# Expert products as three fp32r products, with the weights split on VectorE and x1 kept in DRAM

## Chip, cores and metric

One core of a Trainium2 chip runs the kernel. The metric is the device time of that core in microseconds; the time before is the median of three runs.

## What is computed

One encoder layer over 2048 tokens of width 1024: adaptive modulation, a mixing layer of two attention groups, and a mixture of 32 experts. The change is in the expert part and in the tensor `x1` (the layer's input plus the mixing layer), which is needed again at the very end:

```python
x = x + gt_a * rms_norm(mixed, g_post_attn[l])          # x1
h = rms_norm(x, g_pre_ffn[l]) * (1.0 + sc_f) + sh_f
...
def expert_block(args):                                  # 128 rows of one expert
    xb, e = args
    a = xb @ w_gate[e]                                   # 1024 x 512
    u = xb @ w_up[e]                                     # 1024 x 512
    return (jax.nn.silu(a) * u) @ w_down[e]              # 512 x 1024
...
x = x + gt_f * rms_norm(y, g_post_ffn[l])
```

Each token goes to two of the eight experts of one group, so 4096 rows are dealt to 32 experts and each expert's rows are padded to blocks of 128. With the inputs of the reference (the router worked out from them) 18 experts have one block, 13 have two and one has three: 47 blocks. In the order of the experts 0 to 31 the numbers of blocks are 1 1 1 1 2 1 1 1, 2 2 1 1 2 2 1 1, 1 1 2 1 2 1 1 1, 2 2 2 3 2 2 1 2.

## The kernel before

The program runs in stages with a barrier between them: `modulate`, `split`, `project`, `attend` (twice), `merge`, `route`, `experts`, `combine`. Engines work from their own streams of instructions and meet through semaphores that the code raises and awaits by hand; nothing is scheduled by a tool, so the written order is the order.

`merge` (tiles of 128 tokens) multiplies the mixed heads by `w_out`, forms `x1` in SBUF, normalises it to `h2`, stores `h2` in DRAM and computes the router's logits. It already does its product as three fp32r products of high and low parts. `route` finds each token's experts and builds tables on VectorE: the row ids of each block and, for each block, the slot of its weights.

`experts` (line 1481) is a loop over the 47 blocks. Its weights `t.weights` have two slots of 6 MB, one for even and one for odd experts, 2 MB for each of `w_gate`, `w_up` and `w_down`. SyncE loads an expert into its slot, each piece as soon as the reader of the expert two earlier is done with it (L1013). GpSimd gathers the 128 rows of block g+2 from DRAM by their ids (L1528) and scatters the results of block g to DRAM (L1543). TensorE's turn of the loop, all in fp32, is: gate product of block g (L1582), turning (transposing) the hidden values of block g-1 (L1596), up product of block g (L1589), turning x of block g+1 (L1564), down product of block g-1 (L1606). A product has eight steps of 128 rows by 512 columns; a 128x512 fp32 product shows as two matmul records in the trace. ScalarE copies the turned x out of PSUM (L1640), applies SiLU to the gate product (L1646) and copies half of y (L1651). VectorE copies the turned hidden values (L1675), multiplies gate by up (L1669) and copies the other half of y (L1680).

`combine` (line 1692) runs over 16 tiles of tokens: GpSimd loads the two expert results of a tile, ScalarE and VectorE weight, add and normalise them, VectorE adds `x1` from SBUF (L1750), SyncE stores the result (L1756).

## Time and profile before

| what | value |
|---|---|
| runs | 3358.88, 3367.64, 3373.94 us (median 3367.64) |
| profiled execution: span from the first to the last instruction | 3374.9 us |
| TensorE matmul busy | 2918.1 us, 86% of the span |
| VectorE busy | 1213.2 us, 36% |
| ScalarE busy | 914.9 us, 27% |
| GpSimd busy | 218.6 us, 6% |
| DMA | 481.78 MB, 143 GB/s over the span |
| stages (us of the span) | merge to 2016, route to 2070, experts to 3267, combine from 3276 |

The profiled execution is an execution of its own; its device time is not among those shown, so its span stands for it. It is 7.3 us above the median of the runs. An engine's busy time is the union of its records; a matmul's record lasts longer than the distance to the next matmul, so the pace of a stream of matmuls is read from the starts.

### The profile page before, as it was taken

How to read it: one execution, taken by the hardware profiler on the slowest of the kernel's cores; microseconds unless marked ns; L12 is line 12 of the kernel's file. 1: busy time of each engine (PE TensorE's matmuls, PEld its weight loads, DVE VectorE, ACT ScalarE, POOL GpSimd, SP SyncE). 2: the span in 40 equal slices, each digit the busy share in tenths (PEclk: the TensorE clock that was granted, in tenths of full speed). 3: DMA queues.
4: the chain of work that ended last, by engine and by line, in shares of the span. 5: the costliest groups of instructions: out<-in, count | busy, mean ns of one | idle time of the engine just before them, and what ended most of it. 6: DMA issues, size and time to landing. Idle time of an engine off the chain costs nothing. (4 is left out here: it accounts for less than half of the span.)

```text
span 3374.9 us, 43114 instructions
## 1 busy us (share of the span) xinstructions
PE 2918.1 (86%) x13535; PEld 2035.0 (60%) x13537; DVE 1213.2 (36%) x2830; ACT 914.9 (27%) x1637; POOL 218.6 (6%) x315
## 2 busy tenths in 40 slices
PE   5779999995999999999959985888989899899960
PEld 2457778884777789989858863444444344444430
DVE  2432322112888866755745554000000000000016
ACT  2321211111666654544434430000000000011114
POOL 0011110000000000000000000000101010011011
PEclk9889999997999999999979986999999899999985
DMA  8412223225333322322032324656455656553436
GB/s 291 168 64 100 87 94 106 101 103 155 89 95 100 85 71 79 93 72 83 11 100 101 111 104 183 243 204 250 190 206 202 246 206 237 203 199 133 178 130 237
DMA packets 128817, 481.78 MB, mean 143 GB/s; under 512 B 18236, under 2 KB 34652, under 8 KB 115104
## 3 DMA queue, kind: packets, MB, share of 16 engines
q1 hardware_dynamic: 103088, 381.18, 32.3%
q0 software_dynamic: 23472, 90.35, 7.3%
q10 hardware_dynamic: 2112, 8.39, 0.6%
q8 instruction: 82, 1.34, 0.2%
q14 instruction: 63, 0.52, 0.1%
HBM read 388.03 MB, written 91.83 MB: 142 GB/s over the span
## 5 line engine op out<-in xcount | busy, mean ns | idle before, releaser
L413 PE MATMUL prj_acc<-h_hi,prj_w_hi 128*128 128x512 f32 x800 | 329.8, 412 | 40.2 <-DVE prj_w_lo L590 30.4
L1606 PE MATMUL ex_yp<-ex_weights,ex_hidT 128*128 x752 | 358.3, 632 | 1.7 <-DVE ex_hidT L1675 1.7
L1582 PE MATMUL ex_gp<-ex_weights,ex_xT 128*128 x752 | 332.3, 595 | 1.8 <-ACT ex_xT L1640 1.8
L1589 PE MATMUL ex_up<-ex_weights,ex_xT 128*128 x752 | 330.5, 592 | 0.0
L413 PE MATMUL prj_acc<-h_hi,prj_w_lo 128*128 128x512 f32 x800 | 314.0, 393 | 0.0
L413 PE MATMUL prj_acc<-h_lo,prj_w_hi 128*128 128x512 f32 x800 | 313.4, 392 | 0.0
L872 PEld LDWEIGHTS fox_value<-unit_v,fox_probT 128*128 128x128 f32 x2176 | 271.3, 192 | 16.3 <-ACT fox_probT L902 6.1
L872 PE MATMUL fox_value<-unit_v,fox_probT 128*128 128x64 f32 x2176 | 276.4, 270 | 3.0 <-ACT fox_probT L902 2.6
L1606 PEld LDWEIGHTS ex_yp<-ex_weights,ex_hidT 128*128 128x128 f32 x752 | 151.2, 207 | 176.6 <-issue 176.6
L1582 PEld LDWEIGHTS ex_gp<-ex_weights,ex_xT 128*128 128x128 f32 x752 | 143.3, 191 | 182.3 <-issue 182.3
L1589 PEld LDWEIGHTS ex_up<-ex_weights,ex_xT 128*128 128x128 f32 x752 | 139.8, 191 | 157.8 <-issue 157.8
L1680 DVE COPY ex_y<-ex_yp 128x512 f32<-128x512 f32 x47 | 32.5, 692 | 480.2 <-PE ex_yp L1606 480.2
L413 PEld LDWEIGHTS prj_acc<-h_hi,prj_w_hi 128*128 128x128 f32 x800 | 151.6, 189 | 79.0 <-DVE prj_w_lo L590 30.7
L1640 ACT ACTIVATE ex_xT<-ex_ext 128x512 f32<-128x512 f32 x96 | 53.9, 595 | 506.7 <-PE ex_ext L1564 506.7
L892 ACT ACTIVATE fox_prob<-fox_prob,fox_low 128x128 f32<-128x128 f32 (+15 forms) x128 | 153.6, 1200 | 114.7 <-DVE fox_low L937 114.3
L838 PE MATMUL diff_score<-unit_k_both,unit_q_hi 128*128 128x512 f32 (+2 forms) x320 | 146.0, 456 | 39.5 <-DMA unit_v<-v_d 31.9
L892 ACT ACTIVATE diff_prob<-diff_prob,diff_low 128x128 f32<-128x128 f32 (+15 forms) x128 | 153.9, 1202 | 83.6 <-DVE diff_prob L941 82.0
L413 PEld LDWEIGHTS prj_acc<-h_lo,prj_w_hi 128*128 128x128 f32 x800 | 151.8, 190 | 37.8 <-issue 7.6
L413 PEld LDWEIGHTS prj_acc<-h_hi,prj_w_lo 128*128 128x128 f32 x800 | 151.5, 189 | 33.0
L861 PE MATMUL fox_tposed<-consts_sb,fox_prob 128*128 128x128 f32 x1088 | 163.1, 275 | 0.1
L1564 PE MATMUL ex_ext<-consts_sb,ex_xg 128*128 128x128 f32 x384 | 66.9, 331 | 107.6 <-DMA ex_xg<-h_d,ex_ids_now 107.6
L872 PE MATMUL diff_value<-unit_v,diff_probT 128*128 128x128 f32 x1088 | 153.3, 283 | 7.2 <-ACT diff_probT L902 7.2
(261 smaller groups left out, 4248.4 us busy)
## 6 DMA issues: line engine op xcount, KB each, us to landing
ex_weights<-in_w_gate SPq DMA_DIRECT2D x32, 2048.0 KB, 12.8
ex_weights<-in_w_up SPq DMA_DIRECT2D x32, 2048.0 KB, 18.2
ex_weights<-in_w_down SPq DMA_DIRECT2D x32, 2048.0 KB, 8.8
mod_w_ada<-in_w_ada SPq DMA_DIRECT2D x12, 2048.0 KB, 7.8
cb_y<-y_d POOLq DMA_DIRECT2D x32, 512.0 KB, 4.5
prj_w_raw<-in_w_in POOLq DMA_DIRECT2D x24, 512.0 KB, 4.5
unit_q_hi<-q_hi_d SPq DMA_DIRECT2D x32, 384.0 KB, 4.6
unit_q_lo<-q_lo_d SPq DMA_DIRECT2D x32, 384.0 KB, 5.2
```

Of the source, the lines that this page charges most:

```text
L413: mm = pe.matmul(bank, a_[:, k, :], b_[:, k, rhs_cols], start=(k == 0 and a_ is w_hi[w] and b_ is h_hi), stop=(k == KT - 1 and a_ is w_lo[w]))
L838: pe.matmul(sp_[n % SCORE_BANKS][:, 0:wide], q_hi[b][m][:, rows], k_both[b][m][:, cols], start=True, stop=False)
L861: mm = pe.transpose(tp_[g % TURN_BANKS][:, (k % TPB) * P:(k % TPB + 1) * P], prob[ring(i, m)][:, k * P:(k + 1) * P], t.ident)
L872: mm = pe.matmul(o, probT[n % 3][:, k, :], v[b][:, k * P + cols.start:k * P + cols.stop], start=(k == 0), stop=(k == i))
L892: act.activation(prob[r][:, 0:(i + 1) * P], prob[r][:, 0:(i + 1) * P], ACT.Exp, scale=-1.0, bias=low[:, r, chunks(i) - 1:chunks(i)], accum ...
L1564: mm = pe.transpose(xtp[h][:, j * P:(j + 1) * P], xg[:, h * TPB + j::KT], t.ident)
L1582: mm = pe.matmul(gp[:, :], xT[:, k, :], weight(slot, W_GATE, F, k, 0, F), start=(k == 0), stop=(k == KT - 1))
L1589: mm = pe.matmul(up[:, :], xT[:, k, :], weight(slot, W_UP, F, k, 0, F), start=(k == 0), stop=(k == KT - 1))
L1606: mm = pe.matmul(yp[h][:, :], hidT[:, k, :], weight(slot, W_DOWN, D, k, h * BANK, BANK), start=(k == 0), stop=(k == FT - 1))
L1640: act.activation(xT[:, h * TPB:(h + 1) * TPB, :], xtp[h][:, :].rearrange("p (b n) -> p b n", n=P), ACT.Copy).then_inc(s["x_copied"], 1)
L1680: dve.tensor_copy(y[:, BANK:], yp[1][:, :]).then_inc(s["y_copied_v"], 1)
```

## The change

In `experts` each fp32 product becomes three fp32r products: high part of x by high part of the weights, high by low, low by high, accumulated in the same bank. That needs both parts of the weights, of x and of the hidden values.

The weights: instead of two slots there is one raw copy of one expert (`t.raw`), one high and one low copy (`w_hi`, `w_lo`), so SyncE loads a piece of expert e+1 into the raw tile once that piece of expert e is split. VectorE does nothing else in this stage than split: for each expert, in the order gate, up, down, for each half of a piece (128x2048), a copy to fp32r and a subtraction. A piece may be overwritten only when the last block of the expert before has used it. TensorE waits for the halves by a table `t.ready`.

x and the hidden values: ScalarE copies the turned values out of PSUM as fp32r (the high part), TensorE then adds minus that part into the same bank (a product with a negated identity, `x_rest` and `hidden_rest`), and ScalarE copies what remains as the low part. ScalarE also copies the up product and both halves of y out of PSUM; GpSimd multiplies gate by up.

x1: `merge` keeps two tiles of it and stores each in DRAM; `combine` loads them again, four tiles ahead. The semaphores of `modulate` are cleared at its end. In `route` seven small operations for slots and loads go and two for `ready` come.

```diff
+def load_piece(eng, a, t, e, name):
+
+    rows = D if name != "w_down" else F
+    eng.dma_start(t.raw[name][:, :].rearrange("p (k n) -> p k n", k=rows // P),
+                  a[name][0, bass.ds(e, 1)].rearrange("a (p k) n -> p (a k) n", p=P)).then_inc(t.s_raw[name], 16)
...
-                    load_x(i + 1)
+
+                def store(i, b):
+                    sp.wait_ge(s["x1_steps"], 2 * i + 2)
+                    sp.dma_start(t.x1[bass.ds(i * P, P), :], x1_[b][:, :]).then_inc(s_x1[b], 16)
                     sp.wait_ge(s["h2_steps"], 2 * i + 2)
                     sp.dma_start(t.h2[bass.ds(i * P, P), :], h2[:, :]).then_inc(s["h2_stored"], 16)
...
             @block.sync
             def _(sp):
 
-                for e in range(2):
-                    load_expert(sp, a, t, e, e)
+                for name in PIECES:
+                    load_piece(sp, a, t, 0, name)
...
-                L(dve.tensor_scalar(half[:, :], owneri[:, :], 1, None, ALU.logical_shift_right))
-                L(dve.tensor_scalar(t.loads[:, 1, :], half[:, :], 16.0, None, ALU.mult))
+                for c in range(CHUNKS):
+                    L(dve.tensor_scalar(t.ready[:, c, :], owner[:, :], float(CHUNKS), float(c + 1), ALU.mult, ALU.add))
...
             @block.sync
             def _(sp):
-                with sp.Fori(1, EXPERTS // 2) as pair:
-                    for b in range(2):
-                        e = pair * 2 + b
-
-                        prev = sp.value_load(t.cum_prev[0:1, bass.ds(e, 1)], min_val=0, max_val=MAX_BLOCKS)
-                        load_expert(sp, a, t, e, b, lambda name: sp.wait_ge(s[reader[name]], prev))
+                with sp.Fori(1, EXPERTS) as e:
+                    for name in PIECES:
+
+                        sp.wait_ge(s_split[name], e * CHUNKS)
+                        load_piece(sp, a, t, e, name)
...
-                with pool.Fori(0, total) as g:
-                    fetch(g + 2)
+                def multiply(g):
+                    pool.wait_ge(s["gate_activated"], g + 1)
+                    pool.wait_ge(s["up_copied"], g + 1)
+                    pool.wait_ge(s["hidden_turned"], g)
+                    pool.tensor_tensor(hid[:, :], gate[:, :], up_sb[:, :], ALU.mult).then_inc(s["hidden"], 1)
...
+                with pool.Fori(1, total) as g:
+                    fetch(g + 1)
+                    multiply(g)
+                    send(g - 1)
+                send(last_block(pool))
+                pool.wait_ge(s["gathered"], total * 16 + 16)
                 pool.wait_ge(s["y_stored"], total * 16)
                 pool.sem_inc(s["hold"], 1)
...
+                def x_rest(g):
+                    for h in range(2):
+                        pe.wait_ge(s["x_hi"], 2 * g + h + 1)
+                        pe.matmul(xtp[h][:, :], minus[:, :], xT_hi[:, h * TPB:(h + 1) * TPB, :].rearrange("p b n -> p (b n)"),
+                                  start=False, stop=True, skip_group_check=True).then_inc(s["x_rest"], 1)
+
+                def ready_for(g):
+                    return [pe.value_load(t.ready[0:1, c, bass.ds(g, 1)], min_val=1, max_val=CHUNKS * (EXPERTS + 1))
+                            for c in range(CHUNKS)]
+
+                def products(bank, name, xs, cols, lo, n, ready):
+
+                    steps = PIECE // cols
+                    hi, lo_ = w_hi[name], w_lo[name]
+                    for k in range(steps):
+                        if ready is not None and k % (steps // CHUNKS) == 0:
+                            pe.wait_ge(s_split[name], ready[k // (steps // CHUNKS)])
+                        at = slice(k * cols + lo, k * cols + lo + n)
+                        pe.matmul(bank[:, :], xs[0][:, k, :], hi[:, at], start=(k == 0), stop=False)
+                        pe.matmul(bank[:, :], xs[0][:, k, :], lo_[:, at], start=False, stop=False)
+                        mm = pe.matmul(bank[:, :], xs[1][:, k, :], hi[:, at], start=False, stop=(k == steps - 1))
+                    return mm
+
+                def gate_product(g, ready):
+                    pe.wait_ge(s["x_lo"], 2 * g + 2)
...
+                def down_product(g, half, ready):
+                    if half == 0:
+                        pe.wait_ge(s["hidden_lo"], g + 1)
+                    pe.wait_ge(s["y_copied"], 2 * g + half - (1 if half else 0))
+                    products(yp[half], "w_down", (hidT_hi, hidT_lo), D, half * BANK, BANK, ready if half == 0 else None
+                             ).then_inc(s["down_product"], 1)
+
...
                 turn(1)
+                x_rest(1)
                 total = total_blocks(pe)
                 with pe.Fori(1, total) as g:
-                    slot = slot_of(g)
-                    last = slot_of(g - 1)
-                    loads = loads_for(g)
-                    last_loads = loads_for(g - 1)
-                    gate_product(g, slot, loads)
+                    ready = ready_for(g)
+                    last_ready = ready_for(g - 1)
+                    gate_product(g, ready)
                     turn_hidden(g - 1)
-                    up_product(g, slot, loads)
+                    hidden_rest(g - 1)
+                    up_product(g, ready)
                     turn(g + 1)
-                    down_product(g - 1, last, last_loads)
+                    down_product(g - 1, 0, last_ready)
+                    x_rest(g + 1)
+                    down_product(g - 1, 1, last_ready)
                 end = last_block(pe)
...
+                    return x[:, h * TPB:(h + 1) * TPB, :].rearrange("p b n -> p (b n)")
+
+                def split_x(g):
+
                     for h in range(2):
                         act.wait_ge(s["x_turned"], 2 * g + h + 1)
-
                         act.wait_ge(s["up_product"], g)
-                        act.activation(xT[:, h * TPB:(h + 1) * TPB, :], xtp[h][:, :].rearrange("p (b n) -> p b n", n=P),
-                                       ACT.Copy).then_inc(s["x_copied"], 1)
+                        act.activation(wide(xT_hi, h), xtp[h][:, :], ACT.Copy).then_inc(s["x_hi"], 1)
+                    for h in range(2):
+                        act.wait_ge(s["x_rest"], 2 * g + h + 1)
+                        act.activation(wide(xT_lo, h), xtp[h][:, :], ACT.Copy).then_inc(s["x_lo"], 1)
 
                 def activate(g):
                     act.wait_ge(s["gate_product"], g + 1)
                     act.wait_ge(s["hidden"], g)
                     act.activation(gate[:, :], gp[:, :], ACT.Silu).then_inc(s["gate_activated"], 1)
 
+                def split_hidden(g):
+                    act.wait_ge(s["hidden_turned"], g + 1)
+
+                    act.wait_ge(s["down_product"], 2 * g)
+                    act.activation(wide(hidT_hi, 0), hp[:, :], ACT.Copy).then_inc(s["hidden_hi"], 1)
+                    act.wait_ge(s["hidden_rest"], g + 1)
+                    act.activation(wide(hidT_lo, 0), hp[:, :], ACT.Copy).then_inc(s["hidden_lo"], 1)
+
+                def copy_up(g):
+                    act.wait_ge(s["up_product"], g + 1)
+                    act.wait_ge(s["hidden"], g)
+                    act.activation(up_sb[:, :], up[:, :], ACT.Copy).then_inc(s["up_copied"], 1)
+
                 def copy_y(g):
-                    act.wait_ge(s["down_product"], g + 1)
+
                     act.wait_ge(s["y_stored"], 16 * g)
...
-                end = last_block(dve)
-                copy_hidden(end)
-                copy_y(end)
+                def split_weights(e, free):
+
+                    for n, name in enumerate(PIECES):
+                        dve.wait_ge(t.s_raw[name], e * 16 + 16)
+                        free(name)
+                        for c in range(CHUNKS):
+                            at = slice(c * CHUNK, (c + 1) * CHUNK)
+                            dve.tensor_copy(w_hi[name][:, at], t.raw[name][:, at]).then_inc(s["hi_made"], 1)
+                            dve.wait_ge(s["hi_made"], e * (CHUNKS * len(PIECES)) + (n * CHUNKS + c + 1))
+                            dve.tensor_tensor(w_lo[name][:, at], t.raw[name][:, at], w_hi[name][:, at].bitcast(F32), ALU.subtract
+                                              ).then_inc(s_split[name], 1)
+
+                split_weights(0, lambda name: None)
+                with dve.Fori(1, EXPERTS) as e:
+                    prev = dve.value_load(t.cum_blocks[0:1, bass.ds(e, 1)], min_val=1, max_val=MAX_BLOCKS)
+                    split_weights(e, lambda name: dve.wait_ge(s[reader[name]], prev * 2 if name == "w_down" else prev))
 
 
...
                     dve.wait_ge(s_scaled, i + 1)
-                    dve.tensor_tensor(res[b][:, :], res[b][:, :], t.x1[:, i, :], ALU.add).then_inc(s_out, 1)
+                    dve.wait_ge(s_x1[b], 16 * (i // NB + 1))
+                    dve.tensor_tensor(res[b][:, :], res[b][:, :], x1[b][:, :], ALU.add).then_inc(s_out, 1)
 
             @block.sync
             def _(sp):
+                for i in range(NB):
+                    sp.dma_start(x1[i][:, :], t.x1[i * P:(i + 1) * P, :]).then_inc(s_x1[i], 16)
                 for i in range(TB):
                     sp.wait_ge(s_out, i + 1)
+                    if i + NB < TB:
+                        sp.dma_start(x1[i % NB][:, :], t.x1[(i + NB) * P:(i + NB + 1) * P, :]).then_inc(s_x1[i % NB], 16)
                     sp.dma_start(out[0, i * P:(i + 1) * P, :], res[i % NB][:, :]).then_inc(s_store[i % NB], 16)
                 for b in range(NB):
                     sp.wait_ge(s_store[b], 16 * (TB // NB))
```

Two places show the new order. On VectorE, the body of the expert loop before (`ex_hp`, `ex_yp` are PSUM banks, `ex_gate` and `ex_up` the two products):

```order
L1675 COPY ex_hidT<-ex_hp 128x512 [waits ex_e_down_product]
L1666 REGISTER_ALU
L1669 TENSOR_TENSOR ex_hid<-ex_gate,ex_up 128x512 [waits ex_e_hidden_turned,ex_e_up_product,ex_e_gate_activated]
L1679 REGISTER_ALU [waits ex_e_down_product]
L1680 COPY ex_y<-ex_yp 128x512 [waits ex_e_y_stored]
L1684 REGISTER_ALU
L1684 COMPARE_AND_BRANCH
```

and now, the part of its loop over experts in which the pieces up and down are split (gate stands ahead of them in the same form):

```order
L1740 CAST ex_w_up_hi<-ex_w_up_raw 128x2048 [waits ex_e_up_product,ex_w_up_loaded]
L1741 REGISTER_ALU
L1742 TENSOR_TENSOR ex_w_up_lo<-ex_w_up_raw,ex_w_up_hi 128x2048 [waits ex_e_hi_made]
L1740 CAST ex_w_up_hi<-ex_w_up_raw 128x2048
...
L1748 REGISTER_ALU [waits ex_w_down_loaded]
L1740 CAST ex_w_down_hi<-ex_w_down_raw 128x2048 [waits ex_e_down_product]
L1741 REGISTER_ALU
L1742 TENSOR_TENSOR ex_w_down_lo<-ex_w_down_raw,ex_w_down_hi 128x2048 [waits ex_e_hi_made]
L1740 CAST ex_w_down_hi<-ex_w_down_raw 128x2048
```

Its loop was over blocks and took part in each; now it is over experts, and the split of the down piece waits for `ex_e_down_product`, with the gate piece of the next expert behind it.

On TensorE, the end of the body of the loop now (three products of each step; equal rows are left out):

```order
L1589 REGISTER_ALU [waits ex_e_gathered]
L1593 MATMUL ex_ext<-consts_sb,ex_xg 128x128 [waits ex_e_x_lo]
L1593 MATMUL ex_ext<-consts_sb,ex_xg 128x128 x7
L1644 REGISTER_ALU [waits ex_e_hidden_lo]
L1615 MATMUL ex_yp<-ex_w_down_hi,ex_hidT_hi 128x512 [waits ex_e_w_down_split,ex_e_y_copied]
L1616 MATMUL ex_yp<-ex_w_down_lo,ex_hidT_hi 128x512
L1617 MATMUL ex_yp<-ex_w_down_hi,ex_hidT_lo 128x512
...
L1600 MATMUL ex_ext<-ex_xT_hi,ex_minus_ident 128x512 [waits ex_e_x_hi]
L1599 REGISTER_ALU
L1600 MATMUL ex_ext<-ex_xT_hi,ex_minus_ident 128x512 [waits ex_e_x_hi]
L1615 MATMUL ex_yp<-ex_w_down_hi,ex_hidT_hi 128x512 [waits ex_e_y_copied]
L1616 MATMUL ex_yp<-ex_w_down_lo,ex_hidT_hi 128x512
L1617 MATMUL ex_yp<-ex_w_down_hi,ex_hidT_lo 128x512
```

The down product's two halves now have the two subtracting products of x (`ex_ext<-ex_xT_hi,ex_minus_ident`) between them, and each half of a piece of weights has a wait of its own (`ex_e_w_down_split`).

## Rows read from the trace of the kernel before

**Rows 1.** Stages (busy us, count: PE PEld DVE ACT POOL; clock, DMA share, GB/s): experts, combine.

```profile
2070.00:3265.00 1195.00, 1083.00 (x2828) 515.89 (x2828) 97.36 (x141) 111.37 (x191) 113.47 (x192) 0.95 0.52 200
3290.00:3350.00 60.00, 0.00 (x0) 0.00 (x0) 42.27 (x45) 27.30 (x44) 11.57 (x22) 0.50 0.77 293
```

**Rows 2.** Timeline, expert loop (start, us, engine, line): one turn; its first and last gate product.

```profile
2096.78 3.70 PE L1582 MATMUL ex_gp<-ex_weights,ex_xT 128*128 x8 [0.82 <-ACT ex_xT L1640]
...
2343.60 7.03 PE L1582 MATMUL ex_gp<-ex_weights,ex_xT 128*128 x16
2350.47 0.63 PE L1596 MATMUL ex_hp<-consts_sb,ex_hid 128*128 128x128 f32 x4
2350.94 7.03 PE L1589 MATMUL ex_up<-ex_weights,ex_xT 128*128 x16
2357.81 1.06 PE L1564 MATMUL ex_ext<-consts_sb,ex_xg 128*128 128x128 f32 x8
2358.70 7.03 PE L1606 MATMUL ex_yp<-ex_weights,ex_hidT 128*128 x16
...
3230.84 7.03 PE L1582 MATMUL ex_gp<-ex_weights,ex_xT 128*128 x16
3255.11 7.13 PE L1606 MATMUL ex_yp<-ex_weights,ex_hidT 128*128 x16 [1.67 <-DVE ex_hidT L1675]
```

**Rows 3.** Timeline of the turn behind a one-block expert.

```profile
2282.55 7.03 PE L1582 MATMUL ex_gp<-ex_weights,ex_xT 128*128 x16
2284.62 0.44 SPq L1013 DMA_DIRECT2D ex_weights<-in_w_up  x1
2302.52 1.97 PE L1564 MATMUL ex_ext<-consts_sb,ex_xg 128*128 128x128 f32 x8 [5.60 <-DMA ex_xg<-h_d,ex_ids_now]
2304.28 8.92 PE L1606 MATMUL ex_yp<-ex_weights,ex_hidT 128*128 x16
```

**Rows 4.** Granted clock in the stretch in which that wait ends.

```profile
2302.00:2309.00 7.00, 6.48 (x15) 3.81 (x16) 0.00 (x0) 1.19 (x2) 0.00 (x0) 0.57 0.00 0
```

**Rows 5.** Timeline: fp32r products of the projection, the first and the thirteenth of a run.

```profile
401.18 0.40 PE L413 MATMUL prj_acc<-h_hi,prj_w_lo 128*128 128x512 f32 x1
...
403.94 0.39 PE L413 MATMUL prj_acc<-h_hi,prj_w_lo 128*128 128x512 f32 x1
```

**Rows 6.** Single lines, min/median/max ns: VectorE's subtraction, copy, cast and three-operand form.

```profile
L349 DVE TENSOR_TENSOR h_lo<-hT,h_hi x8: 2281/2284/2293, 156.2 to 171.6; 128x2048 fp32r<-128x2048 f32 x8
L296 DVE COPY mod_tmprow<-mod_summed x2: 426/426/427, 43.8 to 54.0; 128x512 f32<-128x512 f32 x2
L1423 DVE CAST rt_owneri<-rt_owner x1: 196/196/196, 2040.1 to 2040.1; 128x66 int32<-128x66 f32 x1
L1461 DVE SCALAR_TENSOR_TENSOR rows<-rt_tab,rt_unused x1: 228/228/228, 2069.7 to 2069.7; 128x66 uint32<-128x66 f32 x1
```

**Rows 7.** Page, DMA issues: the loads that run without a rival transfer of their size.

```profile
mod_w_ada<-in_w_ada SPq DMA_DIRECT2D x12, 2048.0 KB, 7.8
```

**Rows 8.** Single line: ScalarE emptying a bank of PSUM.

```profile
L1640 ACT ACTIVATE ex_xT<-ex_ext x96: 591/597/599, 2077.6 to 3246.2; 128x512 f32<-128x512 f32 x96
```

**Rows 9.** Timeline, GpSimd in two turns: scatter of y, then gather of x.

```profile
2345.51 0.99 POOL L1543 DMA_INDIRECT y_d<-ex_y,ex_rows_now  x1 [18.54 <-DVE ex_y L1680]
2346.50 0.20 POOL L1525 COPY ex_ids_now<-ids 128x1 uint32 x1
2347.52 0.98 POOL L1528 DMA_INDIRECT ex_xg<-h_d,ex_ids_now  x1 [0.81 <-POOL ex_ids_now L1525]
```

**Rows 10.** Tile ex_xg, the gathers issued at 2347.5 and at 2369.5.

```profile
DMA to landing us min/median/max: 9.3/9.3/9.3
...
DMA to landing us min/median/max: 4.3/4.3/4.3
```

**Rows 11.** Single lines: VectorE's and GpSimd's two-operand work in the projection, side by side.

```profile
L637 DVE TENSOR_TENSOR prj_full<-prj_full,prj_rsin x32: 691/692/935, 232.2 to 501.9; 128x512 f32<-128x512 f32 x32
L442 POOL TENSOR_TENSOR prj_full<-prj_raw,prj_cos x32: 1278/1287/1302, 226.1 to 497.0; 128x512 f32<-128x512 f32 x32
```

206 lines of the change are left out of this document (96 added, 110 removed).

## The prediction, as recorded before the changed kernel ran

> **What bounds the kernel now.** I read the windows by stage first, then the timeline of the stage that the change rewrites. The expert stage takes 1195 of the 3374.9 us and TensorE has matmuls for 1083 of them [rows 1], so TensorE's own work sets most of it. The timeline says how much: in a turn of the loop the gate product starts at 2343.60 and the turning of the hidden values at 2350.47, so one product of eight steps is 6.87 us; the hidden turning is 0.47 (to 2350.94), the turning of x 0.89 (2357.81 to 2358.70) [rows 2]. Three products, 0.47 and 0.89 make 21.97 us with no idle time. The other kind of turn comes behind an expert of one block: gate starts at 2282.55, but x is turned only at 2302.52 after 5.60 us of idle time, released by the gather of x; weight loads of 2 MB were issued at the same moment (L1013, one at 2284.62) [rows 3]. The turning then takes 1.97 instead of 1.06 and the down product 8.92 instead of 7.03 [rows 2, 3], because TensorE's granted clock is at 0.57 in that stretch, most of it at the lower level, 1.2 GHz [rows 4]. Of the 45 turns between the first gate product (2096.78) and the last (3230.84) 16 are of this kind, about 30.1 us each, 29 are near 22.4; together 1134.1 us [rows 2].
>
> **What the three products cost.** In the projection fp32r products of the same shape start at 401.18 and, twelve later, at 403.94, 0.230 us apart, though each record lasts 0.40 [rows 5]. I take 0.231. Eight steps of three are 24 x 0.231 = 5.54 us for a product against 6.87, 4.0 us less in a turn. Against that a turn gains: three subtracting products, 3 x 0.23 = 0.7 us; and a wait behind the hidden turning, since the subtracting product comes right after it and needs ScalarE's copy first. ScalarE's copy takes 0.60 [rows 8]; with some 0.5 us for the end of the turning, the semaphores and the SiLU ahead of it in ScalarE's queue I put 1.1. The wait in x's split is covered by the first half of the down product. An unhindered turn is then 16.6 + 0.47 + 0.89 + 0.7 + 1.1 = **19.8 us** against 22.0.
>
> **What the split costs.** A half piece is 2048 elements: the subtraction is 2.28 us [rows 6]. The copy to fp32r is not in the trace. A VectorE copy from SBUF to SBUF of 512 elements is 0.426; beside it 66 elements cast to another type take 0.196, the three-operand form 0.228 [rows 6]. So a cast too goes at the copy's pace: from 66 elements in 0.196 to 512 in 0.426 is 0.52 ns an element, which makes 1.22 us for 2048, and with the spread of the rows 1.23. The upper bound is the subtraction's 2.28. I take 1.23, the row nearest to it being a change of type that is not slower than a copy. A half piece is 3.6 us, a piece 7.2, an expert 21.6; 32 experts are 690 us of VectorE, hidden by TensorE's 940 unless the order gets in the way.
>
> **It does.** There is one copy of the split weights. The down piece of expert e can be split only when the last block of e-1 is through its down product, and that product stands at the end of the turn in which the first block of e already had its gate and up products. VectorE's order then puts gate of e+1 behind it. If e has two blocks, TensorE spends the next turn on e, and both splits are hidden. If e has one, TensorE needs gate of e+1 at once. Counted from the end of that down product: 0.3 for the semaphore, 7.2 for down, 3.6 for the first half of gate, so the gate product starts at 11.1. After such an idle stretch I expect the low clock for some 5 us: in [rows 3] the two operations lost 0.91 and 1.89 us, 2.8 us in all, and all of the first half's twelve products lie in it at twice 0.21, 5.1 us: 16.2. The second half is ready at 14.7 and ends at 19.2. Hidden turning, 1.8: 21.0. The up product (its halves ready at 18.3 and 21.9) ends at 26.5. Turning of x, down product and the rest of x, 6.9: **33.4**; 0.2 for register waits in VectorE's loop: 33.6 against 30.1. There are 17 of these turns (18 one-block experts; the first expert's down piece needs no wait).
>
> **Gathers.** GpSimd issues scatter and gather 1.9 and 3.9 us after the down product, and a gather lands 4.3 us later with nothing beside it, 9.3 with one weight load under way [rows 9, 10]: 8.2 or 13.2 us into the turn, and x is turned at 12.9. Loads now start when a piece is split, one by one, 7.2 us apart; one of 2 MB takes 7.8 us [rows 7]. Only in the turn that follows a block pair of one expert (14 of them) is a load beside the gather: 0.3 us each by these rows; since two loads may overlap it for a while I put 1.2, 17 us. In the 17 long turns the gather is hidden.
>
> **The sum**, against the profiled span. First to last gate product: 20.3 (first turn) + 17 x 33.6 + 27 x 19.8 + 17 = 1143.1 against 1134.1: **+9**. The tail from the last gate product to the last down product was 31.4 (3230.84 to 3262.2 [rows 2]); now 19.8 + 8.2 = 28.0: **-3.4**. Start of the stage: **-1**, the x split against a faster gate and up product. `route`: seven operations of 0.2 go, two come, and less waits between: **-1.6**. `combine`: its middle already keeps the DMA engines 0.77 busy at 293 GB/s for three transfers of 0.5 MB a tile [rows 1]; a fourth takes 0.77 to 1.03. Tiles come 5.5 us apart and could be held to 5.65 by the transfers: 16 x 0.15 + 1.6 for a later first tile: **+4**, between 0 (the engines move more when asked) and +15. `merge` sends 8 MB more past a TensorE that is busy throughout, `modulate` clears 26 semaphores on SyncE while VectorE and ScalarE split: **+1** for both, bounds 0 and +5. VectorE's old work in the expert stage went elsewhere: ScalarE has eight copies of 0.6 and a SiLU, 5.4 us in a turn of 20; GpSimd's multiplication (1.29 [rows 11]) has a whole gate product of slack. Nothing for either. In all **+8 us**. The profiled span lies 7.3 above the median of 3367.64, so the forecast on the median is 3367.6 + 8 = 3376.
>
> **The rivals.** (a) *VectorE and GpSimd hold each other up.* GpSimd's scatter, copy and gather (0.99 + 0.20 + 0.98) fall into the very 11 us in which TensorE waits for VectorE [rows 9]. If VectorE stands still for them, 17 x 2.2 = 37 us; if the gathers are held up behind copies of 1.2 and subtractions of 2.3 as well, the 15 turns with a split under way lose about 1 us each: +52, 3428. Against it: with both engines on two-operand work VectorE's longest is 0.935 where 0.691 is usual, and GpSimd's stays at 1.29 [rows 11]; for it: 1.23 us copies in such number are new. The Trainium skill, "SBUF — State Buffer", section "SBUF: two separate sides", says that a VectorE copy of fp32 in SBUF takes the port pair that GpSimd also needs, for the whole instruction, and that GpSimd then can't write the descriptors of its transfers; by that rule this rival holds, and the time is its 3428. No row of the trace has a VectorE copy beside a gather; rows 11 show only a quarter of a microsecond. (b) *The copy runs at the subtraction's pace.* A half piece is 4.6 us, a piece 9.2; the long turn's gate starts at 14.2 and up's second half at 28.2, so the turn is 38.1 to 38.5. 17 x 4.7 = +80: 3456. It decides from the first one-block expert on. Against it stands the cast of 0.196. (c) *Faster: the long turn is cheap.* Without the low clock it is 32.0 (17 x 1.4 = 24 us less in all), and with gathers that never wait another 17 goes: 3376 - 41 = 3335; with one of the two, near 3345. For it: the second half of gate is bound by VectorE, not by the clock. (d) *The change doesn't do what it says*: fp32r products among waits and changing operands don't keep the 0.231. At 0.25 it is 47 x 72 x 0.019 = 64 us in the unhindered turns' worst case, about +45 since the long turns hide part: 3420. Against it: the projection changes operands at every step too.
>
> **How the numbers follow.** Forecast (within 0.5%, 3351 to 3384; about what a measurement of this kernel can tell from no change is 0.5%): 0.36. Rival (c): 0.18, all of it faster. Rival (a), in part or whole: 0.28. (b): 0.12. (d): 0.06. The last three are slower: 0.46. The range leaves out most of (b) and the end of (c): 3340 to 3450.
>
> **What would show it.** Right: fp32r products 0.23 apart in the expert stage; casts of 1.23 us; turns of two lengths, near 20 and near 33.5, the long ones exactly behind one-block experts, with TensorE idle about 11 us ahead of the gate product, released by VectorE's subtraction of a gate piece; VectorE near 690 us busy in the stage. Wrong: casts near 2.3 (b); long turns above 35 with casts of 1.2, gaps in VectorE beside GpSimd's work (a); long turns near 32 and no wait for gathers (c); short turns above 20.5 with no wait of TensorE in them (d).

## The result and the profile after

The changed kernel takes 3415.37 us (median of four runs, 3413.49 to 3418.74), the kernel before beside it 3370.79; the ratio is 1.013, 95% interval 1.011 to 1.016. The forecast was 3376, the range 3340 to 3450. The profiled execution spans 3417.1 us against 3374.9: 42.2 us more to account for.

Waits of TensorE in the expert stage of the changed kernel (instruction, what it waited for: us in total, times, longest):

```profile
PE ex_gp L1615 <- DVE ex_w_gate_lo L1742: 181.3, 17, 10.7
PE ex_ext L1593 <- DMA ex_xg<-h_d,ex_ids_now: 47.4, 13, 4.0
PE ex_hp L1638 <- ACT ex_hidT_hi L1699: 35.4, 46, 0.8
PE ex_gp L1615 <- issue: 3.5, 1, 3.5
```

The first row was forecast: 17 waits for VectorE's split of the gate piece, exactly behind the one-block experts. The third is the copy between the hidden turning and the subtracting product. The second is the surprise: 13 waits for a gather, all in turns on the second block of an expert, where I had a short turn with nothing in it (a 14th, at the start of the stage, is not in this window). Groups of the same stage:

```profile
L1742 DVE TENSOR_TENSOR ex_w_up_lo<-ex_w_up_raw,ex_w_up_hi 128x2048 fp32r<-128x2048 f32 x64 | 147.7, 2308 | 2.2
...
L1568 POOL DMA_INDIRECT y_d<-ex_y,ex_rows_now x46 | 120.4, 2618 | 332.5 <-ACT ex_y L1713 332.5
L1740 DVE CAST ex_w_up_hi<-ex_w_up_raw 128x2048 fp32r<-128x2048 f32 x64 | 90.9, 1420 | 0.2 <-PE ex_up L1617 0.2
L1740 DVE CAST ex_w_gate_hi<-ex_w_gate_raw 128x2048 fp32r<-128x2048 f32 x64 | 79.2, 1238 | 24.2 <-PE ex_gp L1617 23.7 <-PEq L1370 0.5
...
L1549 POOL COPY ex_ids_now<-ids 128x1 uint32 (+1 forms) x48 | 74.2, 1546 | 107.4 <-POOLq L1370 101.7 <-PE ex_ext L1593 5.6
```

VectorE's durations are those that were forecast (1.24 and 2.3 us), but for the copies of the up piece, to which the last section comes back. GpSimd's are not: the scatter takes 2.62 us on average where it took 0.99, the copy of one id a row 1.55 where it took 0.20 [rows 9].

Timeline of one second-block turn of the changed kernel (the gate product starts at 2219.59, the next one at 2244.36: 24.8 us):

```profile
2219.59 0.39 PE L1615 MATMUL ex_gp<-ex_w_gate_hi,ex_xT_hi 128*128 128x512 f32 x1
2219.79 1.23 DVE L1740 CAST ex_w_down_hi<-ex_w_down_raw 128x2048 fp32r<-128x2048 f32 x1 [11.06 <-PE ex_yp L1617]
2221.05 2.29 DVE L1742 TENSOR_TENSOR ex_w_down_lo<-ex_w_down_raw,ex_w_down_hi 128x2048 fp32r<-128x2048 f32 x1
2221.21 3.39 POOL L1568 DMA_INDIRECT y_d<-ex_y,ex_rows_now  x1 [6.07 <-ACT ex_y L1713]
2223.26 1.22 DVE L1740 CAST ex_w_down_hi<-ex_w_down_raw 128x2048 fp32r<-128x2048 f32 x1
2224.52 2.29 DVE L1742 TENSOR_TENSOR ex_w_down_lo<-ex_w_down_raw,ex_w_down_hi 128x2048 fp32r<-128x2048 f32 x1
2224.60 2.25 POOL L1549 COPY ex_ids_now<-ids 128x1 uint32 x1
...
2226.84 0.33 SPq L1023 DMA_DIRECT2D ex_w_down_raw<-in_w_down  x1
...
2227.66 1.14 POOL L1552 DMA_INDIRECT ex_xg<-h_d,ex_ids_now  x1 [0.81 <-POOL ex_ids_now L1549]
...
2235.95 1.97 PE L1593 MATMUL ex_ext<-consts_sb,ex_xg 128*128 128x128 f32 x8 [3.54 <-DMA ex_xg<-h_d,ex_ids_now]
```

VectorE splits the down piece at once. The scatter starts beside the subtraction and ends at 2224.60, 0.12 us after the second copy to fp32r; the id copy fills the second subtraction exactly. So the gather is issued 8.1 us into the turn instead of about 4. Meanwhile the finished split has released the next load of the down piece, 0.8 us ahead of the gather, and beside it the gather lands in 8.2 us instead of 4.3. It comes at 2235.9; the turning of x was due 3.54 us earlier.

The third block of expert 27 is the control inside the same trace: same loop, same place, but VectorE has nothing to split, because the next gate piece still waits for its reader. GpSimd there:

```profile
3112.09 1.03 POOL L1568 DMA_INDIRECT y_d<-ex_y,ex_rows_now  x1 [11.81 <-ACT ex_y L1713]
3113.12 0.20 POOL L1549 COPY ex_ids_now<-ids 128x1 uint32 x1
3114.14 0.98 POOL L1552 DMA_INDIRECT ex_xg<-h_d,ex_ids_now  x1 [0.81 <-POOL ex_ids_now L1549]
```

No wait follows, and this turn takes 19.46 us like the other undisturbed ones.

Two more turns of this trace separate the late issue from the slow landing. In the last turn (gate product at 3271.07) GpSimd is held as in the others and the gather goes out 8.1 us into the turn, but there is no weight left to load:

```profile
3272.70 3.39 POOL L1568 DMA_INDIRECT y_d<-ex_y,ex_rows_now  x1 [6.07 <-ACT ex_y L1713]
...
3279.15 0.97 POOL L1552 DMA_INDIRECT ex_xg<-h_d,ex_ids_now  x1 [0.81 <-POOL ex_ids_now L1549]
```

It lands in 4.2 us, and TensorE does not wait. In the turn at 3129.93 nothing holds GpSimd (scatter 1.03 us) and the gather goes out after 3.7 us, beside the load of an up piece. It lands in 8.8 us, 12.5 us into the turn, and TensorE, which turns x at 12.7, again does not wait.

A long turn, and the granted clock in the two stretches behind its wait (windows: us; busy us of PE, PEld, DVE, ACT, POOL; clock; DMA share; GB/s):

```profile
2307.67 0.77 PE L1615 MATMUL ex_gp<-ex_w_gate_hi,ex_xT_hi 128*128 128x512 f32 x1 [10.66 <-DVE ex_w_gate_lo L1742]
2308.23 0.63 PE L1616 MATMUL ex_gp<-ex_w_gate_lo,ex_xT_hi 128*128 128x512 f32 x1
```

```profile
2307.60:2313.00 5.40, 5.33 (x17) 4.33 (x18) 5.33 (x4) 0.00 (x0) 0.00 (x0) 0.69 0.95 364
2313.00:2318.00 5.00, 4.23 (x21) 3.43 (x20) 4.88 (x3) 1.75 (x3) 0.00 (x0) 1.00 0.92 370
```

After 10.66 us idle the products start 0.43 us apart (2308.23, the next one at 2308.66), twice the usual 0.23: the clock is at its lower level, 1.2 GHz, for most of the first stretch and at 2.4 GHz in the second.

**Where the 42.2 us are.** First to last gate product 1170.5 us (2100.54 to 3271.07) against 1134.1: +36.4. First gate product of the loop 22.9 us after the stage's first product, against 20.4: +2.5. Last gate product to last down product 29.9 against 31.4: -1.5. Up to the stage's first product +1.2. From the last down product to the end 116.1 against 112.7: +3.5. Within the +36.4: the 17 long turns take 32.5 us on average, the undisturbed 19.46, and the 13 turns with a late gather 25.0, which is 5.56 more than an undisturbed one: 3.65 of waiting and 1.9 of low clock behind it, 72 us in all.

### The profile page after: what moved, and what is told of

Its sections match the earlier page's. It is cut to its first block and busy times, and to the rows that moved or that the text cites. A ratio compares the mean times of both kernels' runs of the same rounds, so it can differ in the third digit from the quotient of the medians.

```text
span 3417.1 us, 45117 instructions
## 1 busy us (share of the span) xinstructions
PE 2787.7 (82%) x14806; PEld 2294.5 (67%) x14808; DVE 1791.7 (52%) x3067; ACT 1068.2 (31%) x1922; POOL 442.2 (13%) x360
## 5 line engine op out<-in xcount | busy, mean ns | idle before, releaser
L1740 DVE CAST ex_w_down_hi<-ex_w_down_raw 128x2048 fp32r<-128x2048 f32 x64 | 78.3, 1224 | 499.5 <-PE ex_yp L1617 499.5
L1615 PE MATMUL ex_gp<-ex_w_gate_hi,ex_xT_hi 128*128 128x512 f32 x376 | 165.4, 440 | 185.6 <-DVE ex_w_gate_lo L1742 181.3
L1615 PEld LDWEIGHTS ex_gp<-ex_w_gate_hi,ex_xT_hi 128*128 128x128 f32 x376 | 80.6, 214 | 210.3 <-issue 191.8
L948 DVE CUSTOM_DVE_ANT_0 fox_prob<-fox_score,unit_negf,fox_low 128x512 f32<-128x512 f32 (+3 forms) x192 | 124.8, 650 | 88.6 <-PE fox_score L850 50.9
L1693 ACT ACTIVATE ex_gate<-ex_gp 128x512 f32<-128x512 f32 x47 | 28.1, 598 | 455.3 <-PE ex_gp L1617 455.3
L1568 POOL DMA_INDIRECT y_d<-ex_y,ex_rows_now x47 | 121.4, 2583 | 339.0 <-ACT ex_y L1713 339.0
L1616 PE MATMUL ex_gp<-ex_w_gate_lo,ex_xT_hi 128*128 128x512 f32 x376 | 160.4, 427 | 0.0
L1615 PE MATMUL ex_yp<-ex_w_down_hi,ex_hidT_hi 128*128 128x512 f32 x376 | 159.7, 425 | 0.9 <-ACT ex_hidT_lo L1701 0.9
L1617 PE MATMUL ex_gp<-ex_w_gate_hi,ex_xT_lo 128*128 128x512 f32 x376 | 160.2, 426 | 0.0
```

Of the source, the lines that this page charges most:

```text
L948: ins = dve.tensor_tensor_reduce(out=prob[r][:, c * BANK:c * BANK + wd], in0=sp_[n % SCORE_BANKS][:, 0:wd], in1=negf[m][:, c * BANK:c * BA ...
L1568: pool.indirect_dma_start(out=t.y, out_offset=bass.IndirectOffsetOnAxis(ap=rows[:, 0:1], axis=0), in_=y[:, :], in_offset=None).then_inc(s[ ...
L1615: pe.matmul(bank[:, :], xs[0][:, k, :], hi[:, at], start=(k == 0), stop=False)
L1616: pe.matmul(bank[:, :], xs[0][:, k, :], lo_[:, at], start=False, stop=False)
L1617: mm = pe.matmul(bank[:, :], xs[1][:, k, :], hi[:, at], start=False, stop=(k == steps - 1))
L1740: dve.tensor_copy(w_hi[name][:, at], t.raw[name][:, at]).then_inc(s["hi_made"], 1)
```

## The experiments

My theory at this point (T): the loss is the 13 late gathers; each wait needs both the late issue (GpSimd held by VectorE's split) and the slow landing (a weight load beside it). The 17 long waits come from the order of the split around the one copy. Rivals: the gathers are slow by the transfers alone; by the hold alone; the clock is low there for another reason. The expectations of e1 speak of 14 such turns; the trace has 13. Ratios are to the kernel before, whose median beside these runs was 3373 to 3380 us; brackets hold the 95% interval.

**e1: the gather ahead of the scatter.** GpSimd asks for the rows of block g+2 as soon as x of block g+1 is turned, before it waits for the down product.

```diff
+                fetch(2)
                 with pool.Fori(1, total) as g:
-                    fetch(g + 1)
                     multiply(g)
+                    fetch(g + 2)
                     send(g - 1)
...
```

> GpSimd's order in the loop becomes multiply(g), gather of block g+2, scatter of block g-1 (before: gather of g+1, multiply, scatter), so a gather goes out right behind the turning of x (some 6 us ahead of the end of the down product) and has a whole turn to land. Theory T (the loss is 14 gathers that go out at 7.9 instead of 3.9 us into the second-block turns, because GpSimd's scatter and its copy of the ids are held by VectorE's split, and that then land in 8.2 instead of 4.3 us beside a weight load): the 14 waits of 3.4 to 4.0 us ahead of the turning of x go, and the low clock behind them; second-block turns fall from 24.6-25.8 to 19.5 us: 14 x 5.3 = 74 us less than the changed kernel, about 3341, ratio to the kernel before 0.991. The 17 waits of 10.66 us stay. The scatter stays long (3.4 us), since it still meets the split. Rival R1 (the low clock sits in these turns for another reason, the gather only shows it): waits go but the turns stay above 21 us: 3370 or more. Rival R2 (the gather, moved, meets the loads of the turn before and the next one still comes late): half of the waits stay, 3380.

Measured: 3347.78 us, ratio 0.992 (0.991 to 0.994). Second-block turns all take 19.46 us. TensorE's waits in the stage:

```profile
PE ex_gp L1616 <- DVE ex_w_gate_lo L1743: 181.3, 17, 10.7
PE ex_hp L1639 <- ACT ex_hidT_hi L1700: 36.4, 47, 1.1
PE ex_gp L1616 <- issue: 3.5, 1, 3.5
```

The gather row is gone, the long waits stand untouched, and the scatter still takes 3.38 us in these turns: it is held as before, but nothing of TensorE's waits behind it. This order in GpSimd's queue is worth 68 us between the medians and 73.7 between the profiled spans, where the late gathers had cost 72; with it the changed kernel is 0.8% faster than the kernel before. The low clock in these turns went with the waits. e1 takes away both halves of T at once and does not tell them apart.

**e2: the same late gather, without the load beside it.**

```diff
                         sp.wait_ge(s_split[name], e * CHUNKS)
+                        if name == "w_down":
+                            sp.wait_ge(s_split["w_gate"], (e + 1) * CHUNKS)
                         load_piece(sp, a, t, e, name)
```

> SyncE issues the load of the down piece only when the next gate piece is split too, some 7 us later; GpSimd's order is that of the changed kernel. The gather is then still issued at 7.9 us into the turn, but no weight load is beside it. Theory T says that a wait needs both the late issue and the slow landing (margin in these turns 4.7 us, held issue +4.0, landing beside a load +3.9): gathers land in about 4.3 us, at 12.2 us into the turn, before the turning of x at 12.7: no waits, about 70 us less than the changed kernel, 3345. Rival (the hold by VectorE alone causes the wait, or the gather is slow because of the split itself): landing stays near 8 us, waits stay, 3415. The later load itself is expected to cost nothing, a down piece being needed a turn later; if it does cost, VectorE's cast of the down piece starts late behind its load and the 17 long waits grow.

Measured: 3389.11 us, ratio 1.004 (1.003 to 1.006): 26 us won instead of 70. In the second-block turns T held: the gather, issued as late as before, lands in 4.4 us, and the turns take 19.5. But the waits are there again, in the turns after:

```profile
PE ex_ext L1595 <- DMA ex_xg<-h_d,ex_ids_now: 27.4, 13, 2.7
```

Landing time of the gather of one such turn (tile ex_xg):

```profile
DMA to landing us min/median/max: 10.4/10.4/10.4
```

The down load now goes out together with the gate load, and the gate and up loads last longer (11.9 and 10.9 us at the median instead of 8.4 and 7.8); they reach into the next turn, where that gather meets them. In twelve of the 13 turns it is also held for up to 0.9 us (the scatter takes 1.7 to 2.0 us, the gather goes out 4.3 to 4.6 us into the turn instead of 3.7), but that is less than half of the wait of some 2.2 us. In the 13th, at 3104.41, nothing holds GpSimd: the gather goes out at 3.7 us, lands in 9.7, and TensorE waits 0.72. So the landing alone can do it too, if it is slow enough, and T is too narrow where it says that a wait needs both. This is the case that the prediction had priced at 1.2 us a turn, and here it happens.

**e3: no single-operand copy left on VectorE.**

```diff
-dve.tensor_copy(w_hi[name][:, at], t.raw[name][:, at])
+dve.scalar_tensor_tensor(out=w_hi[name][:, at], in0=t.raw[name][:, at], scalar=1.0, in1=t.raw[name][:, at],
+                         op0=ALU.mult, op1=ALU.max)
```

> The copy to fp32r is written as a two-operand operation of VectorE (maximum of the piece times one and the piece, the same values), so the stage has no single-operand VectorE copy left. Expected duration 2.3 us like the subtraction, so a half piece 4.6 and a piece 9.2. If it is the single-operand copy that holds GpSimd (what the port rule says of fp32 copies in SBUF), GpSimd's scatter is back at 0.99 us and its copy of the ids at 0.20, and the waits for gathers go although VectorE is slower. If the two-operand subtraction holds it as well (in the changed kernel the id copy's 2.25 us cover a subtraction exactly), the scatter stays at 3.4 us or longer and the id copy at 2.2 or more. Time in both: 17 long waits grow from 10.66 to about 13.8 us and up's halves come late, +80 against 3415, near 3490; less some 50 with the gathers on time.

Measured: 3436.72 us (one run), less than the 3490 expected: long waits 13.9 us as forecast, but in the loop all gathers but one are on time (that one costs 1.98 us). They go out 5.7 us into a second-block turn, and the slower split releases the load of the down piece only at 9.4. Timeline at the start of a second-block turn:

```profile
2242.28 2.29 DVE L1740 SCALAR_TENSOR_TENSOR ex_w_down_hi<-ex_w_down_raw 128x2048 fp32r<-128x2048 f32 x1 [9.92 <-PE ex_yp L1617]
2243.70 1.77 POOL L1568 DMA_INDIRECT y_d<-ex_y,ex_rows_now  x1 [6.07 <-ACT ex_y L1713]
2244.61 2.29 DVE L1743 TENSOR_TENSOR ex_w_down_lo<-ex_w_down_raw,ex_w_down_hi 128x2048 fp32r<-128x2048 f32 x1
2245.48 1.47 POOL L1549 COPY ex_ids_now<-ids 128x1 uint32 x1
2246.82 2.29 DVE L1740 SCALAR_TENSOR_TENSOR ex_w_down_hi<-ex_w_down_raw 128x2048 fp32r<-128x2048 f32 x1
```

Neither expectation fits whole. The id copy is held until the two-operand operation ends (2246.9). The scatter is held once, until 2244.57, and then needs its usual 0.9 us although the next operation runs: two-operand work holds what GpSimd reads of SBUF, but not the rest of a scatter.

**e4: only single-operand copies.** Left out: the subtraction of experts 1 to 31 (the low part is a second copy of the weights).

```diff
-dve.tensor_tensor(w_lo[name][:, at], t.raw[name][:, at], w_hi[name][:, at].bitcast(F32), ALU.subtract)
+dve.tensor_copy(w_lo[name][:, at], t.raw[name][:, at])
```

> From the second expert on the low part is not a subtraction but a second single-operand copy of the weights (left out: the low part of the weights of experts 1 to 31), so that VectorE has only single-operand copies in the stage, 1.22 us each, 2.45 a half piece, 4.9 a piece. If single-operand copies hold GpSimd, its scatter and id copy last as long as one to two of these copies (1.2 to 2.5 us instead of 0.99 and 0.20); if the subtraction is what holds, they are back at 0.99 and 0.20. The long waits fall from 10.66 to about 7.2 us (0.3 + 4.9 + 2.45 less the turn's own 0.4), 17 x 3.4 = 58 less, and the gathers go out earlier: near 3300 to 3340.

Measured: 3311.53 us (one run), long waits 7.5 us, 13 gather waits of 1.1 to 1.7 us. The same place:

```profile
2210.51 1.23 DVE L1746 CAST ex_w_down_lo<-ex_w_down_raw 128x2048 fp32r<-128x2048 f32 x1
2210.68 2.32 POOL L1568 DMA_INDIRECT y_d<-ex_y,ex_rows_now  x1 [6.07 <-ACT ex_y L1713]
2211.66 1.22 DVE L1740 CAST ex_w_down_hi<-ex_w_down_raw 128x2048 fp32r<-128x2048 f32 x1
2212.91 1.23 DVE L1746 CAST ex_w_down_lo<-ex_w_down_raw 128x2048 fp32r<-128x2048 f32 x1
2213.00 1.18 POOL L1549 COPY ex_ids_now<-ids 128x1 uint32 x1
```

Here the scatter is held twice, until 0.12 us after the next copy ends (2212.88), and the id copy for a whole copy. So both forms hold GpSimd's reads, and only the single-operand copies hold the second part of a scatter or gather. The Trainium skill, "SBUF — State Buffer", section "SBUF: two separate sides", says just this: a VectorE operation with two SBUF inputs excludes only GpSimd operations that read SBUF, a two-port copy excludes the writing of transfer descriptors too, and the blocked engine goes on about 115 ns after the end. The 0.12 us of these traces agree. My prediction had used the half on copies alone.

**e5: x1 through DRAM alone**, in the kernel before: the changed kernel's `merge` and `combine` and the cleared semaphores, with the old experts.

> The kernel before with the changed kernel's merge and combine alone (x1 through DRAM; semaphores of modulate cleared), the experts as before. From the changed kernel's trace: first weight load of the experts 2.9 us later and 3.5 us more from the experts' last product to the end, so +6 us, ratio 1.002 (prediction on record: +4 and +1). If the longer end of the changed kernel came from the low clock or the weights' last state and not from the fourth transfer of a tile, it is +3 or less.

Measured: 3383.4 against 3379.7 us, ratio 1.0008 (0.9993 to 1.0023), so between -2 and +8 us, so the medians cannot tell the expected +6 from nothing. The profiled spans differ by 6.5, of which 4.3 lie behind the experts. What grows there is the wait for the first tile. The first load of y and ScalarE's first weighting, in the kernel before and in the changed one:

```profile
3276.27 0.57 POOL L1716 DMA_DIRECT2D cb_y<-y_d  x1 [8.61 <-PEq L1707]
...
3281.54 1.15 ACT L1725 ACTIVATE cb_y<-cb_y,weight 128x1024 f32<-128x1024 f32 x1 [18.59 <-DMA cb_y<-y_d]
```

```profile
3314.64 0.57 POOL L1776 DMA_DIRECT2D cb_y<-y_d  x1 [8.54 <-PEq L1767]
...
3323.74 1.15 ACT L1785 ACTIVATE cb_y<-cb_y,weight 128x1024 f32<-128x1024 f32 x1 [22.14 <-DMA cb_y<-y_d]
```

It comes 9.1 us after the first load in the changed kernel and 5.3 in the kernel before; in e5 it is 9.4. Four loads of x1 now go out beside the first eight of y, and the first of y lands in 6.5 us instead of 4.0. That they share the DMA engines is my reading; no run moves the loads of x1 away.

**e6: the gate and up pieces of e+1 split ahead of the down piece of e, if e has one block.** A table of one-block experts is made in `route`; VectorE and SyncE branch on it. With more blocks the old order stays: the next gate piece can't be split until the last block is through, and the down product needs its weights earlier.

```diff
+START = [(name, 0) for name in PIECES] + [("w_gate", 1), ("w_up", 1)]
+EARLY = [("w_gate", 1), ("w_up", 1), ("w_down", 0)]
+LATE = [("w_down", 0), ("w_gate", 1), ("w_up", 1)]
...
+                with dve.Fori(1, EXPERTS - 1) as e:
+                    one = dve.value_load(t.one[0:1, bass.ds(e, 1)], min_val=0, max_val=1)
...
+                    with dve.If(one):
+                        for n, (name, d) in enumerate(EARLY):
+                            split(name, e + d, e * 3 + (2 + n), blocks[d])
+                    with dve.Else():
+                        for n, (name, d) in enumerate(LATE):
+                            split(name, e + d, e * 3 + (2 + n), blocks[d])
```

> VectorE and SyncE branch on whether expert e has one block: if so the gate and up pieces of e+1 are split (and their successors loaded) ahead of the down piece of e, else in the old order. The splits of gate then lie behind the gate product of the same turn and TensorE should not wait for them. Theory T (long turns are the order of the split around the one copy, 10.66 us idle and 2 to 2.9 us of low clock): the 17 waits of 10.66 us go, one-block turns are then bound by VectorE's 21.6 us an expert instead of 32.1-32.9. But now the split of down covers the start of every turn that begins an expert's successor, so that GpSimd's scatter and id copy are held there as well and gathers come late in these turns too, up to 17 more waits of 3 to 4 us: 3415 - 17 x 10.5 + 17 x 4 = about 3305. Rival (the transfers become the bound: a load of 2 MB takes 7.8 to 8.5 us, three of them 24 to 25 us): one-block turns of 25 us and waits for weights instead of gathers, 3350.

Measured: 3282.12 us, ratio 0.970 (0.968 to 0.973). TensorE's waits:

```profile
PE ex_ext L1610 <- DMA ex_xg<-h_d,ex_ids_now: 106.4, 30, 6.2
PE ex_hp L1655 <- ACT ex_hidT_hi L1716: 36.5, 47, 1.1
```

The 17 long waits are gone, and 30 gathers are late now instead of 13. The number is what T gave, 17 more, and the mechanism only in part: in six of the new ones the gather goes out 8.1 us into the turn, held as before; in nine it goes out at 5.7 to 6.7 us and lands in 8.8 to 13.2, beside loads that now follow one another closely. TensorE has no waits for weights.

**e7: e6 and e1 together.**

> Both: the gather first and the gate piece split early. If the two losses are independent and nothing new appears: 3415 - 74 - 178 = about 3165, ratio 0.938. Ends: if VectorE's queue is late by a piece in the runs of one-block experts and the clock falls in each of those waits, 17 x 3 more: 3215. If the transfers are the bound (25 us for three loads) 3215 to 3230 as well, with waits of VectorE for its raw pieces in the trace instead of waits for the readers.

Measured: 3141.87 us, ratio 0.929 (0.928 to 0.931), better than the sum of the two (68 and 133 us less would be 3214), since the late gathers that e6 added go too. Starts of two gate products, and the waits:

```profile
2222.81 0.39 PE L1633 MATMUL ex_gp<-ex_w_gate_hi,ex_xT_hi 128*128 128x512 f32 x1
...
2242.28 0.39 PE L1633 MATMUL ex_gp<-ex_w_gate_hi,ex_xT_hi 128*128 128x512 f32 x1
```

```profile
PE ex_hp L1656 <- ACT ex_hidT_hi L1717: 36.5, 47, 1.1
PE ex_yp L1633 <- DVE ex_w_down_lo L1760: 10.5, 5, 2.3
```

Nearly all turns of one-block experts take 19.47 to 19.49 us too. I had expected VectorE's 21.6 us an expert to bound them, but no more than four one-block experts follow one another, and VectorE only falls behind toward the end of such a run (five waits of 2.1 us).

**e8: quarters instead of halves**, on top of e1 (`CHUNKS = 4`).

> On top of e1 (3347.8): pieces are split in quarters instead of halves, so a gate product may start after 0.3 + 7.3 + 1.85 us instead of 0.3 + 7.2 + 3.5; the order of the pieces is the old one. The 17 waits fall from 10.66 to about 9.0; the product's end is still bound by VectorE's pace (the last quarter is ready at 15 us, then two steps at 1.4 us at the low clock), so of a turn 1.0 to 1.5 us are won: 17 to 25 us, 3325. If the number of instructions costs more (each has some 0.03 us between), the whole piece ends 0.25 us later and half of that is lost: 3335. If the long turn is not bound by the first half but by down's and up's ends, nothing: 3348.

Measured: 3448.42 us, ratio 1.020 (1.018 to 1.022): 100 us slower than e1. The 17 waits did fall, to 9.6 us. But the other 28 turns now begin with an idle stretch that no semaphore ends. The first gate product of the loop and one of a later turn:

```profile
2105.03 0.77 PE L1616 MATMUL ex_gp<-ex_w_gate_hi,ex_xT_hi 128*128 128x512 f32 x1 [6.54 <-issue]
...
2246.67 0.47 PE L1616 MATMUL ex_gp<-ex_w_gate_hi,ex_xT_hi 128*128 128x512 f32 x1 [2.43 <-issue]
```

**e9: e8 with fewer register loads.** At the head of its loop TensorE reads `ready` into registers, one for each part and block: eight in e8, four in the changed kernel. The down product here waits for the last quarter alone, so five are left.

```diff
+                def all_of(g):
+                    last = pe.value_load(t.ready[0:1, CHUNKS - 1, bass.ds(g, 1)], min_val=1, max_val=CHUNKS * (EXPERTS + 1))
+                    return [last] + [None] * (CHUNKS - 1)
...
-                    last_ready = ready_for(g - 1)
+                    last_ready = all_of(g - 1)
```

> e8 came out at 3448 instead of 3325: the 17 waits fell to 9.6 as expected, but every other turn starts with 2.43 us of idle time that no semaphore ends, followed by low clock (23.8 instead of 19.5 us). Theory: it is TensorE's register loads from the table ready at the head of the loop, eight in place of four; at the first gate product of the loop the same gap is 3.5 us with four and 6.5 with eight, 0.76 a load. Here the down product waits for the last quarter alone (it is split long before), so five loads are left: the gap is 2.43 - 3 x 0.76 = 0.15 or nothing, the first one 4.3; plain turns are back at 19.5 and long ones at 30.5 to 31: e1's 3347.8 - 17 x 1.3 = 3326. Rival (the gap comes from the waits or from the longer loop body, not from the loads): the gap stays near 2 us, 3430.

Measured: 3342.16 us, ratio 0.991 (0.989 to 0.993). The same two places:

```profile
2102.57 0.77 PE L1620 MATMUL ex_gp<-ex_w_gate_hi,ex_xT_hi 128*128 128x512 f32 x1 [4.23 <-issue]
...
2238.74 0.47 PE L1620 MATMUL ex_gp<-ex_w_gate_hi,ex_xT_hi 128*128 128x512 f32 x1 [0.15 <-issue]
```

With four, five and eight loads the first gap is 3.5, 4.2 and 6.5 us: 0.76 us a load. e9 also drops three waits of the down product, but they stand behind this place, so the first gap cannot come from them. In later turns the first 3.6 us or so are hidden by what TensorE has queued, and the rest is a gap: 0.15 with five, 2.43 with eight. The loads alone do not make a gap: the kernel before reads six such values at the head of its loop, and its first gate product waits 0.82 us, for ScalarE [rows 2]. In the changed kernel the last work ahead of the loop is the rest of x, for which TensorE has just waited for ScalarE, so little is queued; that this is the difference is not tested. Plain turns (those without a long wait) take 19.9 instead of 19.5 in e9, which eats most of what the long turns give (22 us expected, 6 measured in the medians).

## Why the prediction missed and where it held

The time lies inside the range, but 39 us above the forecast of 3376 (44.6 us more than before, where 8 were forecast). That it is not further off is luck in part: one step missed by 55 us, and others, off by 28 us the other way, hid half of it. Step by step:

- *Three products.* Held. fp32r products start 0.23 us apart among waits and changing operands (rival (d) falls); an undisturbed turn takes 19.46 us, forecast 19.8. The hidden turning waits 0.77 us where I had put 1.1.
- *The split.* Held. 1.23 and 2.29 us, so rival (b) falls.
- *The long turn.* 17 of them, behind the one-block experts, with 10.66 us of idle time ahead of the gate product; 32.5 us on average, forecast 33.6: 19.46, the wait, and 2.4 for the low clock. With the shorter plain turns this is 28 us less than the sum had.
- *Gathers: the step that failed.* The prediction read GpSimd's issue times, 1.9 and 3.9 us after the down product, from the trace before, where VectorE is idle at that moment, and kept them for a turn in which VectorE splits. It put the 17 us in the turns behind a pair and none in the second-block turns. Measured: in 13 second-block turns the gather went out at about 8 us and beside a load; 5.56 us each, 72 us. That is +55 against the sum, more than the 34 us by which the spans missed. e1 takes just these waits away and gains 68 us; e2 and the last turn of the changed kernel show that without the load beside it the held gather is in time.
- *Rival (a)* named the mechanism, and its time (3428) is near the measured one, but not for its reasons: its larger part, VectorE standing still in the 17 long turns (37 us), did not happen, as GpSimd is the one that waits there; its smaller part, 1 us in each of 15 turns, was 5.56 in 13, because a late gather also meets the load that the split releases and then lowers the clock. *Rival (c)* (long turns cheap, gathers on time) is nearly what e1 measures, where gathers are on time and the low clock is still there: 3348, priced at 3345.
- *Start of the stage.* Forecast -1, measured +2.5: a gap of 3.5 us ahead of the first gate product of the loop, by e8 and e9 the register loads of `ready`, behind a wait for ScalarE. *Tail:* -3.4 forecast, -1.5 measured. *Combine:* +4 forecast, +3.5 measured, but it sits in the first tile and not in all sixteen. *Route, merge and modulate:* -0.6 forecast, +1.2 measured.

By these terms the forecast's +8 becomes 8 + 55 - 28 + 3.5 + 1.9 - 0.5 + 1.8 = 42, the difference of the spans.

## What to carry to other kernels

When a change gives an engine work in a stretch where it used to be idle, the durations of its neighbours there can't be taken from the trace before; look at what VectorE and GpSimd do at the same moment, and put the GpSimd-issued transfer that someone waits for ahead of the one that no one waits for. An event that frees a buffer also starts the next load, so a transfer that slips behind it pays twice. And where one copy of a buffer serializes two engines, first try the order in which it is refilled: here that alone takes the time from 3415 to 3282 us (e6), and from 3348 to 3142 once the gathers go out first (e7 against e1).

## What the hardware showed that I had not expected

- The hold goes the other way too. The copies of the up piece to fp32r average 1.42 us against 1.22 for the down piece. Twelve of the 64 take 2.28 or 2.29 us, one in each of twelve of the 13 turns with a late gather, and they make up the 12.6 us that these copies lose. The one at 2233.66 stands beside a multiplication of GpSimd's:

```profile
2233.18 1.68 POOL L1559 TENSOR_TENSOR ex_hid<-ex_gate,ex_up_sb 128x512 f32<-128x512 f32 x1 [4.37 <-issue]
2233.66 2.29 DVE L1740 CAST ex_w_up_hi<-ex_w_up_raw 128x2048 fp32r<-128x2048 f32 x1
```

- By the first gaps of these runs a register load in TensorE's stream costs 0.76 us of its sequencer. In this loop four at its head are free, the fifth already shows (0.15 us), and with eight the gap is 2.43 us. In 26 of the 28 turns with this gap the granted clock is 0.66 to 0.68 over the next 5 us, so that such a turn takes 23.8 us; in the other two, that at 2246.67 among them, it stays at 1.00.
- Behind each of the 13 waits of 3.4 to 4.0 us for a gather TensorE's granted clock is at its lower level (1.2 GHz) for a part or the whole of the turning that follows. In the turn shown it is 0.50 over the turning, which takes 1.97 us instead of 1.04. On average 3.65 us of waiting cost 1.9 on top.
